# A head's decays from cumulated sums read back broadcast from DRAM, in place of a product with a triangular matrix

### Which function is being tuned?

```python
gc = jnp.cumsum(chunks(g), axis=-1)              # per head, per chunk
decay = jnp.exp(jnp.where(causal, gc[..., :, None] - gc[..., None, :], -jnp.inf))
kk = jnp.einsum('nbhid,nbhjd->nbhij', kc, kc)
tmat = eye + jnp.where(strict, bc[..., :, None] * kk * decay, 0.0)
u = triangular_solve(tmat, vc * bc[..., None])
w = triangular_solve(tmat, kc * (bc * jnp.exp(gc))[..., None])
attn = jnp.where(causal, jnp.einsum('nbhid,nbhjd->nbhij', qc, kc) * decay, 0.0)
# then a scan over the chunks with a 128x128 state, gated norm, a second (S5) branch, merge, output projection
```

### What does the change do?

The cumulated sums of all heads and chunks are formed once, ahead of the head phase, by one more product with heads and chunks on the partitions; ScalarE copies them from PSUM and stores them in a DRAM scratch of 64 x 128. The columns keep the negated sums (`C_NG`) in place of the log decays. For each head a DMA reads its 8 rows back, broadcast to all 128 partitions (512 KB into `rg`); ScalarE adds the negated sum of the partition and clamps with Relu, chunk by chunk in slots 4 to 11, and takes the exponential of the negative in two halves. For the own rows GpSimd does the add and a clamp from above in one 128x128 instruction (`og`). The decay products, their two PSUM places and GpSimd's 128x1024 multiplication go; the system reads `rg` instead of `Nm`. The row load stands in the queue of the weight loads.

```diff
+    pe.matmul(ps[0:W, 3, 3 * W:3 * W + P], gg, cst[:, LE, :], start=True, stop=True).then_inc(col_pe, 1)
+    act.activation(g_rows, ps[0:W, 3, 3 * W:3 * W + P], ACT.Copy).then_inc(col_act, 1)
+    act.dma_start(g_dram, g_rows).then_inc(g_stored, 16)
-    dve.tensor_copy(cols[:, :, C_G, :], g).then_inc(col_dve, 1)
+    dve.tensor_scalar(cols[:, :, C_NG, :], g_cols, -1.0, None, ALU.mult).then_inc(col_dve, 1)
...
 # SyncE
+    def load_decay(h):
+        if h:
+            for g in range(NQ):
+                sp.wait_ge(a_free[g], a_no(h - 1, ST_KK) + 1)
+        sp.dma_start(flat(rg), g_dram[h * NT:(h + 1) * NT, :].rearrange("n t -> (n t)").unsqueeze(0).to_broadcast([P, T])).then_inc(S["rg_in"], 16)
+    load_decay(0)
     for t in range(TILE_DN + RW, TILE_OUT):
+        for h in range(1, HEADS):
+            if t == tile_of_turn(h + 1) + 2:
+                load_decay(h)
...
 # TensorE
-    def decay(h):
-        pe.wait_ge(S["rg_done"], h + 1)
-        for g in range(NQ):
-            bank = fill_a(h, ST_D, g)
-            pe.matmul(bank, cst[:, LE, :], quad(rg, g).rearrange("p n d -> p (n d)"), start=True, stop=True).then_inc(a_full[g], 1)
-    def own_decay(h):
-        if h:
-            pe.wait_ge(y_done[1], (NL - 1) * h)
-        pe.matmul(ps[:, LB + 1, 0:P], rg[:, NT - 1, :], cst[:, LE, :], start=True, stop=True).then_inc(S["dt_full"], 1)
...
-    if t < HEADS and s == SLOTS - 3:
-        decay(t)
...
 # ScalarE
-    def decay(h):
-        for g in range(NQ):
-            act.wait_ge(a_full[g], a_no(h, ST_D) + 1)
-            if h:
-                act.wait_ge(r_full[g], (NL - 1) * h)
-            act.activation(quad(N_, g), bank4(AB + g), ACT.Exp).then_inc(a_free[g], 1)
+    def decay_offset(h, n):
+        if n == 0:
+            act.wait_ge(S["rg_in"], 16 * (h + 1))
+        elif n == LAST:
+            act.wait_ge(S["dt_done"], 2 * h + 1)
+        act.activation(rg[:, n, :], rg[:, n, :], ACT.Relu, bias=col(h, C_NG, n)).then_inc(S["rg_done"], 1)
+    def decay(h, g):
+        act.wait_ge(S["rg_done"], (NT + NQ) * h + NT + g)
+        act.activation(quad(rg, g), quad(rg, g), ACT.Exp, scale=-1.0).then_inc(S["rg_done"], 1)
...
     if t == 0:
+        split_hi(act, tile + 2)
+        for n in range(NT):
+            decay_offset(t, n)
+        for g in range(NQ):
+            decay(t, g)
         own_decay(t)
...
+    if t < HEADS and DECAY_SLOT <= s < DECAY_SLOT + NT:
+        decay_offset(t, s - DECAY_SLOT)
+    elif t < HEADS and s in (DECAY_SLOT + NT, DECAY_SLOT + NT + 1):
+        decay(t, s - DECAY_SLOT - NT)
-    if t < HEADS and s == SLOTS - 1:
-        decay(t)
...
 # GpSimd
-    tt(rg[:, :, :], cst[:, GT_:GT_ + 1, :].to_broadcast([P, NT, P]),
-       cols[:, h, C_G, :].unsqueeze(2).to_broadcast([P, NT, P]), ALU.mult).then_inc(S["rg_done"], 1)
+    def own_offset(h):
+        pool.wait_ge(S["rg_in"], 16 * (h + 1))
+        if h:
+            pool.wait_ge(S["dt_act"], h)
+        pool.tensor_scalar(og[:, :], rg[:, LAST, :], col(h, C_NG, LAST), 0.0, ALU.add, ALU.min).then_inc(S["dt_done"], 1)
...
 # VectorE, the system
-    ins = dve.scalar_tensor_tensor(N_[:, c, :], N_[:, c, :], csc[:, h % 2, C3, c:c + 1], ps[:, AB + g, n * P:(n + 1) * P],
+    dve.wait_ge(S["rg_done"], (NT + NQ) * h + NT + g + 1)
+    ins = dve.scalar_tensor_tensor(N_[:, c, :], rg[:, c, :], csc[:, h % 2, C3, c:c + 1], ps[:, AB + g, n * P:(n + 1) * P],
```

More of the change, by code:

```diff
@@ L33 @@
 NCONST = LEVEL0 + NL
-C_G, C_BETA, C_EG, C_ES, C_EGL, C_NB, C_HB = range(7)
+C_NG, C_BETA, C_EG, C_ES, C_EGL, C_NB, C_HB = range(7)
 NCOL = 7
@@ L78, with build_program @@
 AX = mybir.AxisListType.X
-def build_program(nc, a, out, y_dram):
+def build_program(nc, a, out, y_dram, g_dram):
     ctx = ExitStack()
@@ L103, in build_program @@
         raw_more = {}
+        g_stored = sem("g_stored")
         def raw_of(t):
@@ L372, in build_program @@
             NK = len(taps_at)
+            g_rows = ksb[0:W, 0, :]
             dg_in = [sem(f"dg_in{n}") for n in range(NK)]
@@ L447, in _ @@
                         sp.wait_ge(y_stored[n], 16 * CT // NY)
+                    sp.wait_ge(g_stored, 16)
                 @block.scalar
@@ L539, in _ @@
                             act.activation(ex3.rearrange("p a b -> p (a b)"), ps[:, 3, 0:3 * HEADS * NT], ACT.Exp).then_inc(col_act, 1)
+                            act.activation(g_rows, ps[0:W, 3, 3 * W:3 * W + P], ACT.Copy).then_inc(col_act, 1)
+                            act.wait_ge(col_act, 6)
+                            act.dma_start(g_dram, g_rows).then_inc(g_stored, 16)
                 @block.gpsimd
@@ L744, in _ @@
                             pe.matmul(ps[:, 3, W:2 * W], cst[:, GT_, :], gg, start=True, stop=True)
-                            pe.matmul(ps[:, 3, 2 * W:3 * W], cst[:, ONES, :], gg, start=True, stop=True).then_inc(col_pe, 1)
+                            pe.matmul(ps[:, 3, 2 * W:3 * W], cst[:, ONES, :], gg, start=True, stop=True)
+                            pe.matmul(ps[0:W, 3, 3 * W:3 * W + P], gg, cst[:, LE, :], start=True, stop=True).then_inc(col_pe, 1)
                 @block.vector
@@ L935, in _ @@
                                              ea.unsqueeze(2).to_broadcast([P, HEADS, NT]), ALU.mult, ALU.mult).then_inc(col_dve, 1)
-                    dve.wait_ge(col_dve, 3)
-                    dve.tensor_copy(cols[:, :, C_G, :], g).then_inc(col_dve, 1)
                     dve.tensor_scalar(cols[:, :, C_BETA, :], cols[:, :, C_BETA, :], 1.0, 0.5, ALU.add, ALU.mult).then_inc(col_dve, 1)
-                    dve.wait_ge(col_dve, 5)
+                    dve.wait_ge(col_dve, 4)
                     dve.tensor_scalar(cols[:, :, C_HB, :], cols[:, :, C_BETA, :], 0.5, None, ALU.mult).then_inc(col_dve, 1)
                     dve.tensor_scalar(cols[:, :, C_NB, :], cols[:, :, C_BETA, :], -1.0, None, ALU.mult).then_inc(col_dve, 1)
-                    dve.wait_ge(col_act, 5)
+                    dve.wait_ge(col_act, 6)
+                    g_cols = ps[:, 3, 0:W].rearrange("p (h n) -> p h n", n=NT)
+                    dve.tensor_scalar(cols[:, :, C_NG, :], g_cols, -1.0, None, ALU.mult).then_inc(col_dve, 1)
                     for n, c in enumerate((C_EG, C_ES, C_EGL)):
@@ L1139, in build_program @@
             sqj = s5("sqj", [P, P])
+            og = s5("og", [P, P])
             flat = lambda t: t[:, :, :].rearrange("p n d -> p (n d)")
@@ L1147, in build_program @@
             SOFF = {"q": 0, "k": CONV_K, "v": 2 * CONV_K}
-            names = ("cw_in", "halo", "const", "rg_done", "mb_done", "c_dve", "c_pool", "ks_full", "rb_done", "ap_full", "xs_done", "st_full",
-                     "s_done", "kq_full", "at_done", "o1_done", "o2_full", "o_done", "dt_full", "dt_act", "dt_done",
+            names = ("cw_in", "halo", "const", "rg_in", "rg_done", "mb_done", "c_dve", "c_pool", "ks_full", "rb_done", "ap_full", "xs_done", "st_full",
+                     "s_done", "kq_full", "at_done", "o1_done", "o2_full", "o_done", "dt_act", "dt_done",
                      "qsq_done", "half_full", "n16_done", "sub_done", "so_done", "den_done", "ro_done", "on_done", "turned", "turned_hi", "turned_lo")
@@ L1163, in build_program @@
             AB, LB, SB, CB = 2, 4, 6, 7
-            ST_D, ST_NK, ST_KK, ST_M1, ST_X1, ST_X2, ST_NV = range(7)
+            ST_NK, ST_KK, ST_M1, ST_X1, ST_X2, ST_NV = range(6)
             def a_no(h, stage):
                 if stage <= ST_KK:
-                    return stage + (7 * h - 1 if h else 0)
-                return 3 + 7 * h + stage - ST_M1 + (3 if stage == ST_NV and h + 1 < HEADS else 0)
+                    return stage + (6 * h - 1 if h else 0)
+                return 2 + 6 * h + stage - ST_M1 + (2 if stage == ST_NV and h + 1 < HEADS else 0)
             fills = []
@@ L1203, in build_program @@
             SLOT_LEVEL = SUB + 1
+            DECAY_SLOT = 4
             SLOTS = SLOT_LEVEL + 2 * (NL - 1)
@@ L1276, in _ @@
                     sp.dma_start(nw[:, :], a["normw"]).then_inc(S["cw_in"], 16)
+                    def load_decay(h):
[4 more added lines that the diff above has]
+                    load_decay(0)
                     for t in range(TILE_DN + RW, TILE_OUT):
+                        for h in range(1, HEADS):
+                            if t == tile_of_turn(h + 1) + 2:
+                                load_decay(h)
                         if t == TILES_LAST[0]:
-                            sp.wait_ge(S["dt_full"], HEADS)
+                            for g in range(NQ):
+                                sp.wait_ge(a_free[g], a_no(HEADS - 1, ST_KK) + 1)
                             sp.wait_ge(conv_ready["k"], HEADS)
@@ L1346, in level_r @@
                                 pe.wait_ge(a_free[g], a_no(h, ST_M1) + 1)
-                                pe.wait_ge(S["dt_act"], h + 1)
                             else:
@@ L1417, in _ @@
                         if t == 0:
-                            decay(t)
-                            own_decay(t)
```

(41 more changed lines are left out.)

### What does the profiler show before the change?

One profiled execution on the slowest core, in us unless ns is written; L12 is line 12 of the kernel. 1 busy time (PEld: TensorE's weight loads), 2 busy tenths in 40 slices (PEclk: granted clock), 3 DMA queues, 4 the chain that ended last, 5 costly groups with the idle time before them and its releaser, 6 DMA issues. The chain is left out here.

```text
span 800.0 us, 10481 instructions; the slowest of 8 cores (777.6 to 800.0 us)
## 1 busy us (share of the span) xinstructions
PE 677.3 (85%) x3704; PEld 538.8 (67%) x3704; DVE 497.1 (62%) x1255; ACT 314.6 (39%) x668; POOL 340.1 (43%) x218
## 2 busy tenths in 40 slices
PE   2867997199769788999999999999999998795954
PEld 2434997065645566977878878878788787584743
DVE  2266899996133158276657766677667664648544
ACT  3454505021432243252443534535345344543632
POOL 0053589152131348234264162450724326965552
PEclk9888887578779999699999999999999999899978
DMA  8746000014094213001001010000100101555260
GB/s 259 250 148 197 27 0 1 0 31 109 13 292 181 86 52 106 27 1 53 28 30 51 1 54 27 27 29 25 54 27 1 54 27 54 177 165 184 79 263 27
DMA packets 21524, 64.39 MB, mean 80 GB/s; under 512 B 7200, under 2 KB 7968, under 8 KB 20192
## 3 DMA queue, kind: packets, MB, share of 16 engines
q1 hardware_dynamic: 19888, 59.51, 22.5%
q10 hardware_dynamic: 1584, 4.21, 1.6%
HBM read 61.74 MB, written 0.79 MB: 78 GB/s over the span
## 5 line engine op out<-in xcount | busy, mean ns | idle before, releaser
L134 POOL TENSOR_TENSOR wL<-raw,wH 128x1024 fp32r<-128x1024 f32 x59 | 143.9, 2445 | 186.3 <-ACT wH L130 186.1
L139 PE MATMUL ps<-hH,wH 128*128 128x512 f32 (+1 forms) x320 | 130.9, 409 | 0.7 <-POOL wL L134 0.7
L1666 POOL TENSOR_TENSOR mb<-Nm,cst 128x512 f32<-128x512 f32 x48 | 67.7, 1431 | 140.4 <-DVE Nm L1789 139.6
L141 PE MATMUL ps<-hH,wL 128*128 128x512 f32 (+1 forms) x320 | 119.2, 372 | 0.0
L140 PE MATMUL ps<-hL,wH 128*128 128x512 f32 (+1 forms) x320 | 118.9, 371 | 0.0
L130 ACT ACTIVATE wH<-raw 128x1024 fp32r<-128x1024 f32 x67 | 70.4, 1057 | 51.7 <-PE ps L141 26.4
L139 PE MATMUL ps<-wH,hH 128*128 128x512 f32 x152 | 71.7, 472 | 18.7 <-POOL wL L134 14.0
L141 PEld LDWEIGHTS ps<-hH,wL 128*128 128x128 f32 x320 | 61.2, 191 | 10.9
L139 PEld LDWEIGHTS ps<-hH,wH 128*128 128x128 f32 x320 | 61.5, 192 | 8.2 <-POOL wL L134 1.1
L140 PE MATMUL ps<-wL,hH 128*128 128x512 f32 x152 | 65.6, 432 | 0.0
L140 PEld LDWEIGHTS ps<-hL,wH 128*128 128x128 f32 x320 | 61.7, 193 | 5.7
(11 more groups left out here) (392 smaller groups left out, 1418.7 us busy)
## 6 DMA issues: line engine op xcount, KB each, us to landing
raw<-in_w_dram SPq DMA_DIRECT2D x67, 512.0 KB, 4.0
wada<-in_wada_dram SPq DMA_DIRECT2D x8, 1024.0 KB, 6.7
wada<-in_wada_dram SPq DMA_DIRECT2D x2, 2048.0 KB, 17.8
xr<-in_x_dram ACTq DMA_DIRECT2D x5, 512.0 KB, 8.2
xr<-in_x_dram SPq DMA_DIRECT2D x3, 512.0 KB, 8.3
kc<-in_w_dram SPq DMA_DIRECT2D x2, 512.0 KB, 4.9
cst<-in_cst_dram SPq DMA_DIRECT2D x1, 640.0 KB, 10.4
s5b<-in_s5b_dram SPq DMA_DIRECT2D x1, 512.0 KB, 9.9
```

What stands on the lines that cost most here:

```text
L134: ins = eng.tensor_tensor(wL[:, t % RS, :], raw_of(t), wH[:, t % RS, :].bitcast(F32), ALU.subtract)
L139: pe.matmul(dst, lh, rh, start=first, stop=False)
L141: return pe.matmul(dst, ll, rh, start=False, stop=last)
L1666: tt(quad(mb, g), quad(N_, g), cst[:, LEVEL0 + l:LEVEL0 + l + 1, :].to_broadcast([P, GT, P]), ALU.mult).then_inc(S["mb_done"], 1)
```

### How long did it take before?

| | |
|---|---|
| time, median of 3 runs | 799.89 us (799.54 to 801.65) |
| profiled execution, its own time | 801.76 us |
| its span, slowest core (cores 777.6 to 800.0) | 800.0 us |
| TensorE busy | 677.3 us (85%) |
| VectorE busy | 497.1 us (62%) |
| GpSimd busy | 340.1 us (43%) |
| ScalarE busy | 314.6 us (39%) |
| HBM over the span | 78 GB/s |

### What was predicted before the run?

TensorE was taken to set the pace in the head phase; 13 us from seven steady turns plus 1.5 us from the first, less about 0.5 us of added cost, gave 786 us, range 778 to 794.

### Did it help?

Run time went up by 2.4%.

The changed kernel took 823.75 us (median, 818.81 to 842.05) against 800.77 us for the kernel before in the same comparison; the ratio is 1.0244, 95% interval 1.0146 to 1.0343. It is slower, where 786 us was forecast. Disturbed runs, in which one die's cores ran at a lower clock than the other's, are left out of the ratios, but not of the medians and ranges, and a kernel that has no other runs gets no ratio.

A forecast was written before the change was run, and what follows sets the result against it.

The forecast's parts named there:

- The sum: Head phase: 13 us saved over seven steady turns, 1.5 us in the first turn, about 0.5 us of added cost.
- 2.9 us of passes a turn: ScalarE, each head: eight added passes of about 0.37 us, 2.9 us a turn, said to fit its idle time.
- the strongest way to slower: Row load lands late behind weights; ScalarE's wait idles TensorE some 4 us a turn; about 812 us; slower had chance 0.07.
- The saving at the end of a steady turn: Key transposes, limited by VectorE's last step on the keys: 1.4 us a turn, 1.7 us with the own-row product.
- 2.6 us of products and wait: TensorE's queue, steady turn: decay products 1.96 us, wait for ScalarE 0.34, own-row product about 0.3; 2.6 us at most.
- The first turn: First head's turn: TensorE's idle time and 3.68 us of decay products go, ScalarE's new work delays keys; 1.5 us saved.

### Why was the prediction wrong?

**The main cause.** The row load of each head, the DMA that brings its cumulated sums, was issued too late. It shares the queue of the weight loads and stood behind one that waits for a free buffer, so it went out at the moment ScalarE asked for its rows, 13 us after its own condition was met (419.34 against 406.2 us in the traced turn). ScalarE then waited 4 to 7 us in each turn, and with it the state chain, whose next product TensorE awaits in its fixed order. With this load alone put two weight loads earlier, and all else of the change kept, the kernel took 783.82 us in place of 823.75 us: 0.9835 of the kernel before instead of 1.0244 of it.

**The step that failed.** The sum set the landing of the row load at nothing. It said that ScalarE gains 2.9 us of passes a turn, "which its idle time holds"; that is right for the work and says nothing about when its data come. The late landing stood in the forecast as the strongest way to slower, at 812 us and with a chance of 0.07. What was measured in its place: over the eight heads ScalarE waited 37.4 us for the rows on the slowest core. The trace of before already held the signs: the weight load ahead of the row load's place was issued at 418.86 us, just behind the split that frees its buffer, and ScalarE's scaling of the chain's product (`xs`) in slot 3, just ahead of where the change has its first offset, ran at 419.06 us.

```profile
416.45 2.38 POOL L134 TENSOR_TENSOR wL<-raw,wH 128x1024 fp32r<-128x1024 f32 x1 [2.62 <-ACT wH L130]
...
418.86 0.33 SPq L123 DMA_DIRECT2D raw<-in_w_dram  x1
...
419.06 0.37 ACT L1550 ACTIVATE xs<-ps,cols 128x128 f32<-128x128 f32 x1 [2.14 <-PE ps L1403]
```

Read with the landing time of a 512 KB load, 4.0 us in the page of the profile before, they put the rows at ScalarE some 4 us late in every turn.

**The price of that way.** The forecast's way to slower took 4 us of idle TensorE a turn and had no term for the clock. In the traced turn TensorE idles 1.98 us, 2.07 us by the chain's next step against the kernel before, since the slot's projection products cover the rest of the wait. Then its clock falls to 0.50 for some 3 us, by which the next steps of the chain lose another 1.6 us. The end of the turn gives 1.3 us back: 2.07 + 1.61 - 1.34 = 2.34 us, the 53.96 us against 51.62 us.

Over all cores the two parts can be told apart. From the second head's keys to the eighth's there are six steady turns on a core, and the records of the granted clock tell how long it was at 0.50 in each (length of the turn in us; the last kernel on cores 0 to 3, the others on all eight):

| kernel | no time at 0.50 | some 3 us at 0.50 | more | mean of all |
|---|---|---|---|---|
| before | 48 turns, 51.5 to 51.7 | none | none | 51.62 |
| the change | 7 turns, 52.3 to 52.8 | 25 turns, 53.5 to 56.1 | 16 turns, 55.5 to 58.8 | 54.71 |
| the change, load early | 30 turns, 50.2 to 50.3 | 18 turns, 51.3 to 52.0 | none | 50.82 |
| before, with the wait alone | 47 turns, 53.1 to 53.7 | 1 turn, 55.4 | none | 53.42 |
| before, with the wait and two passes | 16 turns, 53.8 to 54.3 | 7 turns, 55.4 to 55.9 | 1 turn, 57.6 | 54.61 |

The change loses 54.71 - 51.62 = 3.09 us a turn. Its seven turns at full clock average 52.5 us, so the late rows, with the saving set against them, cost about 0.9 us a turn; the other 2.2 us are the share of the turns in which the clock fell. That split is an estimate, since in the fifth of the six turns TensorE also waits longer (3.3 to 5.1 us). The wait alone, put into the kernel before on a load of the same size that nothing reads, costs 11.4 us (ratio 1.0141), nearly all at full clock. With two short passes of ScalarE behind it, as the change has, it costs 21.2 us (1.0245), and the clock falls there too, though in fewer turns than in the change. What makes it fall so often in the change stays open.

**What was right.** The saving at the end of a steady turn was put at 1.4 us, limited by VectorE's last step on the keys, or 1.7 with the own-row product. With the load early the turn is 50.25 us at full clock, 1.37 us less than before, and TensorE waits 0.40 us for that very step in most turns; of the 2.6 us of products and wait that leave its queue, VectorE keeps the rest. The first turn was put at 1.5 us and gave 4.1 on the slowest cores: from TensorE's last product of the stage before to the first keys it took 30.9 us before and 26.8 us after. ScalarE's passes on the rows did delay its first eviction of the keys, to 270.68 us, but the second, which VectorE's steps on the keys follow, waited for TensorE again (until 273.57 us).

**What was luck.** With the load early the kernel took 783.8 us, near the forecast of 786 us, and 13.4 us less than the kernel before by the medians. The parts do not add up as the forecast has them. In 18 of 48 steady turns the clock fell at the turn's end, within about 2 us of the transposes of the keys, where TensorE now waits twice in 2.3 us (0.30 and 0.40 us) and before waited once (0.34 us); that this second wait is the cause is not shown by a run of its own. So the mean saving of a steady turn is 51.62 - 50.82 = 0.80 us and not 1.37 us, and the first turn gave more than its term. And in the profiled execution with the load early the stages ahead of the head phase, which run at changing clocks in all kernels, ended 3.4 us earlier than before in the mean of the cores.

**ScalarE's work.** The offsets take 0.39 us each (393 ns in the mean of the 64), where 0.37 was taken from a pass of the same shape. The Trainium skill, "ScalarE: Activation LUTs", section "What ACT_TABLE_LOAD costs", gives about 280 ns plus 0.833 ns a column for a pass with a bias from a column; an estimate from it is 387 ns at 128 columns, and the trace's 393 ns agrees. No cost of theirs shows where they run between steps of the chain with their rows at hand: that is the turn of 50.25 us. Moved four slots later, with the load left where it was, the exponentials ran ahead of a copy that the inversion needs, TensorE idled 1.08 us there, and the kernel took 842.55 us, with TensorE at 0.50 for some 30 us in such a turn.

### What carries over to other kernels?

Here a load added to a queue waited for a weight load ahead of it, which waited for its buffer: read from the trace when its place in the queue is reached, not when its own condition is met, and compare that plus the landing time with the moment its consumer asks. ScalarE was busy 24.4 of 57 us before (43%), and still its wait for the rows, in its fixed order, held the state chain of another head: idle time of an engine is no proof of slack. Where TensorE runs with few gaps at full clock, price a new idle stretch by more than its length, and look at the granted clock just behind it: in the change, by the estimate above, the turns in which it fell make up 2.2 of the 3.1 us lost a turn.

### What did the runs show of the hardware that was not expected?

Short idle stretches went together with very different losses of clock. In the chain's slots of the kernel before with the wait alone, stretches of 1.2 to 2.0 us left the clock at 1.00 in 47 of 48 steady turns, while one of 1.98 us in the changed kernel and one of 2.00 us with two passes behind the wait were followed by about 3 us at 0.50, half of full speed (1.2 in place of 2.4 GHz). In the changed kernel the clock fell around this stretch in 36 of 48 steady turns, with 1.8 to 5.1 us of idle time, and held in 12, with 1.8 to 3.3 us. With the load early it fell in 18 of 48 turns near the transposes of the keys, where the idle stretches are 0.3 to 0.6 us. An idle stretch of 1.08 us at the start of the inversion's small products was followed by some 30 us at 0.50 on one core, while another core with an idle stretch of 1.09 us at the same point of the program lost nothing in that turn. What decides between them is open.
